# Two transformer blocks on one core: rope scores by half rows, an earlier start of the down projection's weights, and the pooling as shifted sums

## The chip, the cores and the metric

The kernel runs on one core of a Trainium2 chip. The metric is the device time of one execution in microseconds (us). TensorE does the matrix products, VectorE, ScalarE and GpSimd the elementwise work, SyncE starts the weight loads. In the profile these engines are PE (PEld is its load of stationary operands), DVE, ACT, POOL and SP.

## The reference, cut to what matters

256 tokens (and 256 context tokens in the second block) of width 2048 pass a first block (attention of three kinds, then a feed-forward part with a causal convolution) and a second block with a pooling layer and a layer of latent attention (MLA). The parts around the change:

```python
# first block, feed-forward
u = causal_dwconv(h @ w_up, conv_w, conv_b);  gate, up = split(u)
x = x + (silu(gate) * up) @ w_down                     # d_ff 5632
# second block, layer 1, for latent and context tokens each on its own
u, gate = split(h @ w_in)                              # 2048 + 2048
# 4 groups of 512 channels, windows 2, 4, 8, 16, centred, valid positions only
p[t] = mean(u[t - win//2 : t + win - win//2]) - u[t]
y = (einsum(p, w_grp) + b_grp) * scale
out = (y * silu(gate)) @ w_out
# second block, layer 2: 16 heads, 512 keys (context and latent), 256 latent queries
s = (q_nope . k_nope + q_rope . k_rope) * MLA_SCALE    # 128 + 64; k_rope is shared by all heads
o = softmax(s) @ v
# both layers: shift, scale, gate = split(silu(c) @ ada_w + ada_b), for c and c_ctx (adaLN)
```

## The kernel before

Every large product is made of three in fp32r: high by high, high by low and low by high part. Weights come in chunks of two k-tiles by 512 columns (512 KB). A chunk passes a ring of four slots in each of three buffers: SP's DMA writes `raw` (load_chunk, L536), ScalarE rounds it to `hi` (split_hi, L550), VectorE subtracts to get `lo` (split_lo, L554), and TensorE multiplies (by_tokens, L614, with the tokens as the stationary operand; by_channels, L626, with the weights as the stationary operand). VectorE's step frees the raw slot, TensorE's last product (chunks_used) frees the other two. Helpers `his` and `los` issue these steps for a range of chunks; each engine has its own fixed order, written out by hand. The ada_w chunks of the second block's adaLN go through the same raw ring between the others: VectorE adds them into `ada_acc` with four scalar_tensor_tensor steps per chunk (L583; the first steps of a sum are L577), without ScalarE and TensorE. Lists such as DOWN_ORDER and POOL_ORDER hold the order of weight and adaLN chunks. PSUM has eight banks of 128 x 512.

The feed-forward's last up panel is made by up_and_gate (ACT L1328, DVE L1746): ScalarE and VectorE take it out of PSUM with the convolution's taps, multiply by the silu of the gate panel, and split the product into `g_hi` and `g_lo`. Behind it comes the down projection, two loops over two panels of 512 columns, 22 weight chunks a panel, with 16 adaLN chunks spread evenly in each loop. During the second loop ScalarE starts the load of `poolm`, four banded 256 x 256 matrices of the pooling (1 MB).

The pooling layer runs pool_group four times (ACT L1396, DVE L1858, PE L2346), each over 18 weight chunks, W0 to W17 here. W0 to W7 make the u panel, by tokens, in banks 0 to 3. ScalarE copies it to `u` (L1403). W8 and W9 begin the gate panel, by channels, in banks 4 to 7. Then 32 products with `poolm` (L2372) make the windows' means minus u, ScalarE and VectorE split these into `pt_hi` and `pt_lo`, W10 and W11 go on with the gate, W12 and W13 are the group's own weights w_grp on pt, and W14 to W17 end the gate. VectorE adds bias and scale (L1873), ScalarE takes the silu of the gate (L1420), VectorE multiplies (L1889). A group carries 16 adaLN chunks, from behind W4 to behind W15; A7 below is the one behind W7, and A8 to A13 the six that follow it to W14 when counted in the ring. Each group's two adaLN sums are turned by turn_ada on TensorE (L663).

The MLA layer works on pairs of heads, eight times; pair_keys, pair_values (L2506), pair_scores and the others are interleaved over two pairs. The scores of head h and token tile tt have a bank of their own, m = 2 h + tt; each has three products with k_nope (L2519) and three with k_rope (L2521). `kr` holds the rope keys twice, for either head with zeros in the other half of the 128 rows, and so a rope product always has 128 rows. pair_columns (L2543) turns the gated result `om`, pair_out and pair_out_lo (L2041) split it into `om_hi` and `om_lo`.

## Time and profile before

| | us |
| --- | --- |
| median of 3 runs | 2369.81 |
| lowest and highest | 2366.88 and 2371.77 |
| the profiled execution | 2373.02 |
| its span (first to last instruction) | 2370.8 |

The profiled execution's mean granted TensorE clock was 0.994 of full. A row of the timeline is: start, duration, engine, line, operation, output and inputs, shape, count; in brackets the idle time before it and what ended that. A row of the chain of waits is: start, duration, engine and what it worked on.

### The profile page before, as it was taken

The page shows a single profiled execution, that of the slowest core. Times are in us where ns is not written, and L with a number is a line of the kernel's source. Part 1 is how long each engine was busy: PE and PEld are TensorE (multiplying, and loading weights), DVE is VectorE, ACT ScalarE, POOL GpSimd, SP SyncE. Part 2 cuts the span into 40 slices and gives each one's busy share as a digit, 9 for nine tenths or more (in the row PEclk, how much of TensorE's full clock was granted, in tenths as well). Part 3 has the DMA queues.
Part 4 walks back from the last instruction along what each step waited for, and adds up shares of the span by engine and source line. Part 5 has one row for each costly group of instructions (what it writes and reads, how often), then busy time and mean ns, then how long its engine had stood idle before and what let it go on. Part 6 is the DMA issues. An engine that isn't in the chain of part 4 may idle for free.

```text
span 2370.8 us, 30944 instructions
## 1 busy us (share of the span) xinstructions
PE 2310.1 (97%) x11045; PEld 1909.0 (81%) x11045; DVE 1677.0 (71%) x2395; ACT 1045.7 (44%) x1506; POOL 72.5 (3%) x113
## 2 busy tenths in 40 slices
PE   8999999999999999999999999999999899999997
PEld 6778778878778778777788888888788798999976
DVE  5368866588877887677887666758775778665554
ACT  5476555555555555434363222223322634534333
POOL 1021210000000000000000000000000000000000
PEclk9999999999999999999999999999999999999999
DMA  7956544567676767677775554646664357422243
GB/s 242 195 155 197 178 135 150 178 213 226 217 224 210 236 207 232 215 260 230 248 233 169 162 164 145 196 141 197 218 199 153 112 178 215 137 73 65 71 151 133
DMA packets 225513, 430.33 MB, mean 182 GB/s; under 512 B 13799, under 2 KB 38623, under 8 KB 224128
## 3 DMA queue, kind: packets, MB, share of 16 engines
q1 hardware_dynamic: 222112, 418.96, 57.0%
q10 hardware_dynamic: 2720, 9.83, 1.3%
q8 instruction: 66, 1.08, 0.2%
q14 instruction: 39, 0.32, 0.0%
q0 software_dynamic: 576, 0.14, 0.0%
HBM read 426.16 MB, written 2.72 MB: 181 GB/s over the span
## 4 chain that ended last, share of the span: by engine, by line
PE 65%; issue 18%; DVE 6%; DMA 6%; ACT 3%; DVEq 0%; POOL 0%; SPq 0%; ACTq 0%; POOLq 0%
PE ps L614 40%; PE ps L649 10%; PE ps L626 9%; DMA raw<-in_w_down 2%; DVE lo L554 2%; DVE ada_acc L583 2%; ACT hi L550 2%; DMA raw<-in_w_in 2%; DMA raw<-in_w_up 1%; PE ps L2372 1%; PE ps L663 1%; PE ps L2268 1%; DMA xres<-in_x 1%; DVE ustage L1740 1%; ACT ustage L1323 0%
## 5 line engine op out<-in xcount | busy, mean ns | idle before, releaser
L550 ACT ACTIVATE hi<-raw 128x1024 fp32r<-128x1024 f32 x604 | 634.7, 1060 | 1115.3 <-PE ps L614 531.6
L554 DVE TENSOR_TENSOR lo<-raw,hi 128x1024 fp32r<-128x1024 f32 x604 | 731.5, 1223 | 480.7 <-ACT hi L550 477.8
L583 DVE SCALAR_TENSOR_TENSOR ada_acc<-raw,csil,ada_acc 128x512 f32<-128x512 f32 x720 | 492.3, 747 | 4.8 <-DMA raw<-in_ada_w 4.8
L614 PE MATMUL ps<-hi,h_hi 128*128 128x512 f32 x960 | 382.1, 398 | 1.7 <-DVE lo L554 1.7
L614 PE MATMUL ps<-hi,h_lo 128*128 128x512 f32 x960 | 378.8, 395 | 0.0
L614 PE MATMUL ps<-lo,h_hi 128*128 128x512 f32 x960 | 378.8, 395 | 0.0
L614 PE MATMUL ps<-hi,g 128*128 128x512 f32 x704 | 229.1, 401 | 10.9 <-DVE lo L554 10.9
L614 PEld LDWEIGHTS ps<-hi,h_hi 128*128 128x128 f32 x960 | 180.8, 188 | 46.0 <-DVE lo L554 5.3
L614 PEld LDWEIGHTS ps<-hi,h_lo 128*128 128x128 f32 x960 | 180.8, 188 | 42.4
L614 PEld LDWEIGHTS ps<-lo,h_hi 128*128 128x128 f32 x960 | 180.9, 188 | 40.4
L614 PEld LDWEIGHTS ps<-hi,g 128*128 128x128 f32 x704 | 134.0, 190 | 46.2 <-DVE lo L554 8.8
L649 PE MATMUL ps<-hi,h_hi 128*128 128x512 f32 (+1 forms) x352 | 142.2, 404 | 3.1 <-DVE h_lo L764 3.1
L614 PE MATMUL ps<-lo,g 128*128 128x512 f32 x352 | 140.0, 398 | 0.0
L649 PE MATMUL ps<-hi,h_lo 128*128 128x512 f32 (+1 forms) x352 | 136.5, 388 | 0.0
L649 PE MATMUL ps<-lo,h_hi 128*128 128x512 f32 (+1 forms) x352 | 136.4, 388 | 0.0
L614 PE MATMUL ps<-hi,y_rest 128*128 128x512 f32 x384 | 121.9, 396 | 0.0
L614 PE MATMUL ps<-hi,k_hi 128*128 128x448 f32 (+2 forms) x288 | 103.4, 359 | 6.4 <-DVE lo L554 4.5
L614 PE MATMUL ps<-hi,k_lo 128*128 128x448 f32 (+2 forms) x288 | 102.3, 355 | 0.0
L614 PE MATMUL ps<-lo,k_hi 128*128 128x448 f32 (+2 forms) x288 | 102.0, 354 | 0.0
L626 PE MATMUL ps<-h_hi,hi 128*128 128x512 f32 x256 | 102.0, 398 | 0.0
L626 PE MATMUL ps<-h_hi,lo 128*128 128x512 f32 x256 | 101.0, 395 | 0.0
L626 PE MATMUL ps<-h_lo,hi 128*128 128x512 f32 x256 | 101.0, 395 | 0.0
(330 smaller groups left out, 3491.8 us busy)
## 6 DMA issues: line engine op xcount, KB each, us to landing
raw<-in_ada_w SPq DMA_DIRECT2D x192, 512.0 KB, 4.2
raw<-in_w_up SPq DMA_DIRECT2D x176, 512.0 KB, 4.5
raw<-in_w_down SPq DMA_DIRECT2D x88, 512.0 KB, 5.2
raw<-in_w_in SPq DMA_DIRECT2D x84, 512.0 KB, 4.6
raw<-in_pool_w_in SPq DMA_DIRECT2D x64, 512.0 KB, 4.2
raw<-in_mla_w_in SPq DMA_DIRECT2D x56, 448.0 KB, 3.9
raw<-in_w_out SPq DMA_DIRECT2D x32, 512.0 KB, 3.7
raw<-in_pool_w_out SPq DMA_DIRECT2D x32, 512.0 KB, 4.7
```

What stands on the lines that cost most here:

```text
L550: act.activation(hi[:, slot, :, :], raw[:, slot, :, :], ACT.Copy).then_inc(hi_split, 1 + ada)
L554: dve.tensor_tensor(lo[:, slot, :, :], raw[:, slot, :, :], hi[:, slot, :, :].bitcast(F32), ALU.subtract).then_inc(lo_split, 1)
L583: ins = dve.scalar_tensor_tensor(acc, raw[:, slot, k, :], csil[:, v, kt:kt + 1], acc, ALU.mult, ALU.add)
L614: mm = pe.matmul(ps[:, bank, 0:n], tokens(a, kt0 + k, tok), w[:, slot, k, col0:col0 + n], start=first and k == 0 and s == 0, stop=last and ...
L626: mm = pe.matmul(ps[:, bank0 + n, :], w[:, slot, k, n * P:(n + 1) * P], a[:, kt0 + k, :], start=first and k == 0 and s == 0, stop=last and ...
L649: mm = pe.matmul(ps[:, PAIR * half + tok, 0:width], x, w[:, k, :], start=first and k == 0 and s == 0, stop=last and k == nk - 1 and s == 2)
L663: mm = pe.transpose(ps[:, bank + at * P // W, at * P % W:at * P % W + P], ada_acc[:, a, v, q * P:(q + 1) * P], ident)
L1740: ins = dve.scalar_tensor_tensor(conv[which][:, m, back:SEQ], turned_u(m)[:, 0:SEQ - back], cols[:, bass.ds(ch + vec[0] * P + vec[1], 1)], ...
L2268: mm = pe.transpose(turned_u(m)[:, tok * P:(tok + 1) * P], ustage[:, which, tok, m * P:(m + 1) * P], ident)
L2372: mm = pe.matmul(ps[:, m, s * SEQ + c0:(s + 1) * SEQ], u[:, TT * (1 - s) + k, m * P:(m + 1) * P], poolm[:, bass.ds(n, 1), k, c0:].rearrang ...
```

## The change

1. Feed-forward and down projection. In the last up panel ScalarE and VectorE also split the down projection's weight chunks 4, 5 and 6 (DOWN_AHEAD), between their own steps. The adaLN chunks of the down projection begin behind eight weight chunks (DOWN_ADA). Banks of some small transposes move. `poolm` goes; `edges` (32 KB) is loaded in its place.
2. Pooling. The u panels are made by channels; in the first group the first four chunks are done for context and latent tokens in turn, each with 256 columns. ScalarE copies the panel into the padded `upad`, the second half of the channels first. Window sums are made by doubling, each level one add of shifted rows of 4 x (256 and up to 14 more) columns, n+1 levels in group n, and a multiplication of the ends by `edges`: for channels 0 to 255 of the group on VectorE, for the others on GpSimd. VectorE makes mean minus u with one scalar_tensor_tensor per half, ScalarE and VectorE split it. W8 to W13 are gate chunks, W14 and W15 the group's weights, W16 and W17 end the gate. Bias and scale move to ScalarE. From the second group on the u panel waits on TensorE for the first two silus of the group before (gate_silu4).
3. Heads. `kr` is compact: both copies stand in one 128-row tile, head h in rows 64 h to 64 h + 63; four transposes instead of eight. A rope product has 64 rows, and the two heads alternate; m becomes 2 tt + h; all products with k_nope come first, then those with k_rope. pair_columns moves into the middle of pair_values, pair_out ahead of ScalarE's last weight parts, pair_out_lo ahead of pair_v.
4. A semaphore for a small table is merged into another, and clearing `kr` is dropped.

The diff, cut to its core:

```diff
-DOWN_ORDER = turn_order(2 * FT // CK_T, evenly(2 * FT // CK_T, 2 * CH))
+DOWN_ADA = [2 * RING + m * (2 * FT // CK_T - 2 * RING - 2) // (2 * CH) for m in range(2 * CH)]
+DOWN_ORDER = turn_order(2 * FT // CK_T, DOWN_ADA)
+DOWN_AHEAD = 3
...
-        def by_channels(pe, c, slot, a_hi, a_lo, kt0, bank0, first, last, ada=0):
+        def by_channels(pe, c, slot, a_hi, a_lo, kt0, banks, first, last, ada=0, part=slice(0, NT * P), frees=True):
...
+        U_BANKS = [(0, 1, 6, 7)] + [(0, 1, 2, 3)] * (POOL_G - 1)
+        GATE_BANKS = [(2, 3, 4, 5)] + [(4, 5, 6, 7)] * (POOL_G - 1)
...
+        def window_sums(e, n, half, signal):
+
+            step = sum(range(1, n + 1)) + n
+            spans = [(0, SEQ)]
+            for level in range(n, 0, -1):
+                spans.insert(0, (spans[0][0] - 2 ** (level - 1), spans[0][1] + 2 ** (level - 1)))
+            src = upad[:, 2 * half:2 * half + 2, :, :].rearrange("p m s t -> p (m s) t")
+            buffers = windows[half][0], windows_dve2[n] if half == 0 else windows[1][1]
+            for level, (a, b) in enumerate(spans):
+                to = buffers[level % 2]
+                back, ahead = (1, 0) if level == 0 else (2 ** (level - 1), 2 ** (level - 1))
+                if level:
+                    e.wait_ge(signal, step + level)
+                e.tensor_tensor(to[:, :, reach + a:reach + b], src[:, :, reach + a - back:reach + b - back],
+                                src[:, :, reach + a + ahead:reach + b + ahead], ALU.add).then_inc(signal, 1)
+                src = to
+                yield
+            left = POOL_WINDOWS[n] // 2
+            ends = src[:, :, reach:reach + SEQ].rearrange("p r (a l) -> p r a l", l=left)[:, :, 0:SEQ // left:SEQ // left - 1, :]
+            e.wait_ge(signal, step + n + 1)
+            e.tensor_tensor(ends, ends, edges[:, n, :, 0:left].unsqueeze(1).to_broadcast([P, 4, 2, left]), ALU.mult).then_inc(signal, 1)
+            yield
+            pool.wait_ge(g_lo_done, FREE + N_UP)
+            pool.memset(upad[:, :, :, :], 0.0).then_inc(edges_loaded, 1)
...
+            pool.wait_ge(edges_loaded, 17)
+            for n in range(POOL_G):
+                pool.wait_ge(u_ready, 2 * n + 1)
+                for _ in window_sums(pool, n, 1, pool_summed):
+                    pass
...
-                if not last:
+                if last:
+                    his(act, C_DOWN, 0, 0, RING, RING + 1)
+                else:
                     his(act, first, i, step, ahead(CH), ahead(CH + 2))
                 tap_two(n, 1)
-                if not last:
+                if last:
+                    his(act, C_DOWN, 0, 0, RING + 1, RING + DOWN_AHEAD)
+                else:
                     his(act, first, i, step, ahead(CH + 2), ahead(CH + 5))
...
-                    act.dma_start(poolm[:, :, :, :], consts["pool"]).then_inc(poolm_loaded, 16)
+                    act.dma_start(edges[:, :, :, :], consts["edges"]).then_inc(edges_loaded, 16)
...
-                act.activation(u[:, :, :], ps[:, 0:4, :], ACT.Copy).then_inc(u_ready, 1)
-                his(act, C_POOL, i, step, ahead(CH), ahead(CH + 2))
+                act.wait_ge(edges_loaded, 17)
                 act.wait_ge(pt_lo_done, FREE + n)
+                for half in (1, 0):
+                    b0 = U_BANKS[n][2 * half]
+                    act.activation(upad[:, 2 * half:2 * half + 2, :, reach:reach + SEQ],
+                                   ps[:, b0:b0 + 2, :].rearrange("p m (s t) -> p m s t", s=2), ACT.Copy).then_inc(u_ready, 1)
+                his(act, C_POOL, i, step, ahead(CH), ahead(CH + 4))
                 for m in range(4):
-                    act.wait_ge(pooled, n * 4 + m + 1)
-                    act.activation(pt_hi[:, m, :], ps[:, m, :], ACT.Copy).then_inc(pt_hi_done, 1)
+                    act.wait_ge(pooled, n * 2 + m // 2 + 1)
+                    act.activation(pt_hi[:, m, :].rearrange("p (s t) -> p s t", s=2), upad[:, m, :, reach:reach + SEQ], ACT.Copy)\
+                       .then_inc(pt_hi_done, 1)
+                his(act, C_POOL, i, step, ahead(CH + 4), ahead(CH + 8))
+                act.wait_ge(chunks_used, done(CH + 7))
+                act.wait_ge(cols_ready, 5)
+                for m in range(4):
+                    ins = act.activation(y[:, n * 4 + m, :], ps[:, U_BANKS[n][m], :], ACT.Identity,
+                                         scale=col(V_POOL_S, n * 4 + m), bias=col(V_POOL_B, n * 4 + m))
+                ins.then_inc(grouped, 1)
...
+                if last:
+                    los(dve, C_DOWN, 0, 0, RING, RING + 1)
                 older_taps(n, 1)
+                if last:
+                    los(dve, C_DOWN, 0, 0, RING + 1, RING + 2)
                 dve.wait_ge(gate_silu, n + 1)
                 dve.tensor_tensor(product[:, :, :], conv[0], conv[1], ALU.mult).then_inc(gated, 1)
-                if not last:
+                if last:
+                    los(dve, C_DOWN, 0, 0, RING + 2, RING + DOWN_AHEAD)
+                else:
...
-                split(place_of(0) + RING, place_of(CH + 2) + RING)
+                split(place_of(0) + RING, place_of(CH) + RING)
+                dve.wait_ge(u_ready, 2 * n + 2)
+                dve.wait_ge(edges_loaded, 17)
+                sums = window_sums(dve, n, 0, dve_summed)
+                for k in range(3):
+                    for _ in itertools.islice(sums, 2):
+                        pass
+                    split(place_of(CH + k) + RING, place_of(CH + k + 1) + RING)
+                for half, signal in enumerate((dve_summed, pool_summed)):
+                    dve.wait_ge(signal, sums_done(n))
+                    v = upad[:, 2 * half:2 * half + 2, :, reach:reach + SEQ].rearrange("p m s t -> p (m s) t")
+                    dve.scalar_tensor_tensor(v, window_total(n, half)[:, :, reach:reach + SEQ], 1.0 / POOL_WINDOWS[n], v,
+                                             ALU.mult, ALU.subtract).then_inc(pooled, 1)
+                    if half == 0:
+                        split(place_of(CH + 3) + RING, place_of(CH + 4) + RING)
+                dve.wait_ge(pooled, 2 * n + 2)
                 for m in range(4):
                     dve.wait_ge(pt_hi_done, n * 4 + m + 1)
-                    ins = dve.tensor_tensor(pt_lo[:, m, :], ps[:, m, :], pt_hi[:, m, :].bitcast(F32), ALU.subtract)
+                    ins = dve.tensor_tensor(pt_lo[:, m, :].rearrange("p (s t) -> p s t", s=2), upad[:, m, :, reach:reach + SEQ],
+                                            pt_hi[:, m, :].rearrange("p (s t) -> p s t", s=2).bitcast(F32), ALU.subtract)
                 ins.then_inc(pt_lo_done, 1)
...
-                    panel_by_tokens(pe, C_POOL, i, POOL_ORDER, e * POOL_W, h4_hi, h4_lo, streams, W)
+                    pe.wait_ge(gate_silu4, (n - 1) * 4 + 2)
+                    for j in range(CH):
+                        at = C_POOL + place(POOL_ORDER, e * POOL_W + j)
+                        by_channels(pe, i * step + at, at % RING, h4_hi, h4_lo, CK_T * j, U_BANKS[n], j == 0, j == CH - 1, ada_behind(at))
...
-                for j in range(2):
-                    chunk(j, h4_hi, h4_lo, CK_T * j, 4, j == 0, False)
-
-                pe.wait_ge(u_ready, n + 1)
-                if n == 0:
-                    pe.wait_ge(poolm_loaded, 16)
-                for m in range(4):
-                    for s in range(2):
-                        for k in range(TT):
-
-                            c0 = k * (P - max(POOL_WINDOWS) // 2)
-                            mm = pe.matmul(ps[:, m, s * SEQ + c0:(s + 1) * SEQ], u[:, TT * (1 - s) + k, m * P:(m + 1) * P],
-                                           poolm[:, bass.ds(n, 1), k, c0:].rearrange("p a b -> p (a b)"),
-                                           start=k == 0, stop=k == TT - 1)
-                    mm.then_inc(pooled, 1)
-                for j in range(2, 4):
-                    chunk(j, h4_hi, h4_lo, CK_T * j, 4, False, False)
+                for j in range(6):
+                    chunk(j, h4_hi, h4_lo, CK_T * j, GATE_BANKS[n], j == 0, False)
+                pe.wait_ge(u_ready, 2 * n + 2)
                 pe.wait_ge(pt_lo_done, FREE + n + 1)
-                for j in range(4, 6):
-                    chunk(j, pt_hi, pt_lo, CK_T * (j - 4), 0, j == 4, j == 5)
-                for j in range(6, 10):
-                    if j == 8:
+                for j in range(6, 8):
+                    chunk(j, pt_hi, pt_lo, CK_T * (j - 6), U_BANKS[n], j == 6, j == 7)
+                for j in range(8, 10):
+                    if j == 9:
                         pe.wait_ge(grouped, FREE + n + 1)
-                        pe.wait_ge(lo_split, i * step + C_POOL + POOL_ORDER.index((True, (2 * e + 1) * CH - 1)) + RING + 1)
+                        pe.wait_ge(lo_split, i * step + C_POOL + POOL_ORDER.index((True, (2 * e + 2) * CH - 1)) + RING + 1)
                         turn_ada(pe, ada0, 0, 0)
-                    if j == 9:
-                        pe.wait_ge(lo_split, i * step + C_POOL + POOL_ORDER.index((True, (2 * e + 2) * CH - 1)) + RING + 1)
-                        turn_ada(pe, ada0 + 1, 1, 2)
-                    chunk(j, h4_hi, h4_lo, CK_T * (j - 2), 4, False, j == 9)
+                        turn_ada(pe, ada0 + 1, 1, U_BANKS[n][2])
+                    chunk(j, h4_hi, h4_lo, CK_T * (j - 2), GATE_BANKS[n], False, j == 9)
...
-                    for h in range(2):
-                        for i in range(NT):
-                            mm = pe.transpose(ps[:, 4 + h, i * P:(i + 1) * P], kr[:, i, h, :], ident)
+                    for i in range(NT):
+                        mm = pe.transpose(ps[:, 4, i * P:(i + 1) * P], kr[:, i, :, :].rearrange("p h e -> p (h e)"), ident)
...
-                for m in range(4):
-                    if first and m == 2:
+                for tt in range(TT):
+                    q = slice(tt * P, (tt + 1) * P)
+                    if first and tt == 1:
                         pe.wait_ge(v_ready, FREE + 1)
-                    if m == 3:
-                        pe.wait_ge(om_lo_done, FREE + p)
-                    h, q = m // TT, slice(m % TT * P, m % TT * P + P)
-                    for s, (a, k) in enumerate(((qn_hi, kn_hi), (qn_hi, kn_lo), (qn_lo, kn_hi))):
-                        pe.matmul(ps[:, 4 + m, :], a[:, h, q], k[:, h, :], start=s == 0, stop=False)
+                    for h in range(2):
+                        if (tt, h) == (1, 1):
+                            pe.wait_ge(om_lo_done, FREE + p)
+                        for s, (a, k) in enumerate(((qn_hi, kn_hi), (qn_hi, kn_lo), (qn_lo, kn_hi))):
+                            pe.matmul(ps[:, 4 + 2 * tt + h, :], a[:, h, q], k[:, h, :], start=s == 0, stop=False)
+                for tt in range(TT):
+                    q = slice(tt * P, (tt + 1) * P)
                     for s, (a, k) in enumerate(((qr_hi, kr_hi), (qr_hi, kr_lo), (qr_lo, kr_hi))):
-                        mm = pe.matmul(ps[:, 4 + m, :], a[:, q], k[:, h, :], start=False, stop=s == 2)
-                    mm.then_inc(mscored, 1)
+                        for h in range(2):
+                            rows = slice(h * ROPE, (h + 1) * ROPE)
+                            mm = pe.matmul(ps[:, 4 + 2 * tt + h, :], a[rows, q], k[rows, :], start=False, stop=s == 2)
+                            if s == 2:
+                                mm.then_inc(mscored, 1)
...
-                pair_values(i + 1)
-                pair_columns(i)
+                pair_values(i + 1, between=lambda: pair_columns(i))
```

## Rows read from the trace of the kernel before

**Rows 1.** The page's engine line, busy us
```profile
PE 2310.1 (97%) x11045; PEld 1909.0 (81%) x11045; DVE 1677.0 (71%) x2395; ACT 1045.7 (44%) x1506; POOL 72.5 (3%) x113
```

**Rows 2.** Windows: length, PE, PEld, DVE, ACT, POOL, clock, DMA
```profile
1392.96:1500.42 107.46, 107.46 (x482) 87.90 (x481) 73.14 (x97) 25.20 (x27) 0.00 (x0) 1.00 0.54 166
2093.34:2120.94 27.60, 27.60 (x180) 25.34 (x179) 16.86 (x37) 11.27 (x18) 0.00 (x0) 1.00 0.22 66
```

**Rows 3.** Chain of waits in the second pool group
```profile
1404.11 5.31 PE ps L2372 x32
...
1409.42 33.46 PE ps L626 x144
...
1455.80 44.62 PE ps L614 x192
```

**Rows 4.** Timeline of VectorE in the second pool group
```profile
1395.32 2.73 DVE L583 SCALAR_TENSOR_TENSOR ada_acc<-raw,csil,ada_acc 128x512 f32<-128x512 f32 x4
...
1406.80 1.33 DVE L1866 TENSOR_TENSOR pt_lo<-ps,pt_hi 128x512 fp32r<-128x512 f32 x2
...
1428.22 1.22 DVE L554 TENSOR_TENSOR lo<-raw,hi 128x1024 fp32r<-128x1024 f32 x1
...
1436.72 2.97 DVE L1873 TENSOR_SCALAR y<-ps,cols 128x512 f32<-128x512 f32 x4
1439.60 2.36 DVE L554 TENSOR_TENSOR lo<-raw,hi 128x1024 fp32r<-128x1024 f32 x2
```

**Rows 5.** Timeline of ScalarE at the end of that group
```profile
1455.90 1.06 ACT L550 ACTIVATE hi<-raw 128x1024 fp32r<-128x1024 f32 x1 [5.39 <-PE ps L626]
1456.86 1.07 ACT L1420 ACTIVATE u<-ps 128x512 f32<-128x512 f32 x2
```

**Rows 6.** By line, ns (least, median, most); the third beside GpSimd's adds
```profile
L1135 POOL TENSOR_TENSOR stage<-proj,hrs x48: 395/402/2027, 160.3 to 352.1; 128x128 f32<-128x128 f32 x48
...
L1119 POOL TENSOR_TENSOR hss<-hss,head_eps x6: 202/216/218, 131.7 to 303.0; 128x16 f32<-128x16 f32 x5, 128x4 f32<-128x4 f32 x1
...
L583 DVE SCALAR_TENSOR_TENSOR ada_acc<-raw,csil,ada_acc x3: 885/885/887, 243.2 to 244.9; 128x512 f32<-128x512 f32 x3
...
L583 DVE SCALAR_TENSOR_TENSOR ada_acc<-raw,csil,ada_acc x720: 731/746/894, 144.6 to 2003.0; 128x512 f32<-128x512 f32 x180
```

**Rows 7.** Timeline of TensorE in a pair of heads
```profile
2086.93 0.28 PE L2506 MATMUL ps<-hi,ckv_lo 128*128 128x256 f32 x1
2087.05 0.28 PE L2506 MATMUL ps<-hi,ckv_hi 128*128 128x256 f32 x1
...
2088.55 0.40 PE L2521 MATMUL ps<-kr_hi,qr_hi 128*128 128x512 f32 x1
2088.78 0.39 PE L2521 MATMUL ps<-kr_lo,qr_hi 128*128 128x512 f32 x1
```

**Rows 8.** By line: the transposes of the rope keys
```profile
L2457 PE MATMUL ps<-ident,kr x8: 271/272/273, 2032.5 to 2033.3; 128*128 128x128 f32 x8
```

**Rows 9.** Timeline of TensorE behind the last pair of heads
```profile
2268.98 0.51 PE L614 MATMUL ps<-hi,om_hi 128*128 128x512 f32 x1 [1.41 <-DVE om_lo L2041]
```

**Rows 10.** TensorE's timeline, down projection, two longest waits
```profile
983.87 0.77 PE L614 MATMUL ps<-hi,g 128*128 128x512 f32 x1 [4.66 <-DVE lo L554]
...
1057.68 0.50 PE L614 MATMUL ps<-hi,g 128*128 128x512 f32 x1 [2.40 <-DVE lo L554]
```

**Rows 11.** Windows behind those two waits, columns as in rows 2
```profile
984.00:987.20 3.20, 3.20 (x8) 2.53 (x9) 3.20 (x6) 0.17 (x1) 0.00 (x0) 0.51 0.98 413
1058.00:1062.00 4.00, 4.00 (x12) 3.13 (x11) 3.87 (x5) 0.99 (x1) 0.00 (x0) 0.60 0.73 231
```

**Rows 12.** Timeline of VectorE at the start of the down projection
```profile
975.64 3.34 DVE L1740 SCALAR_TENSOR_TENSOR ustage<-ps,cols,ustage 128x255 f32<-128x255 f32 x8 [6.04 <-ACT ustage L1323]
...
982.51 1.22 DVE L554 TENSOR_TENSOR lo<-raw,hi 128x1024 fp32r<-128x1024 f32 x1
```

**Rows 13.** Waits in the down projection: total, times, longest
```profile
ACT hi L550 <- DMA raw<-in_w_down: 67.1, 34, 7.5
```

More of the change, by code:

```diff
@@ L1 @@
+import itertools
 import math
@@ L994, in two_block_kernel, with sums_done, window_total @@
         GATE0 = Q_RANK + KV_RANK + ROPE
+        def window_sums(e, n, half, signal):
[19 more added lines that the diff above has]
+            yield
+        def sums_done(n):
+            return sum(m + 2 for m in range(n + 1))
+        def window_total(n, half):
+            return (windows[half][0], windows_dve2[n] if half == 0 else windows[1][1])[n % 2]
         VECS = vectors(t)
```

147 lines of the change are left out of this document (73 added, 74 removed).

## The prediction

> **What bounds the kernel now.** The page's engine line comes first: TensorE is busy for 97% of the span [rows 1], so only what shortens its work or the waits in front of it can move the end. The stretches that are changed come next, by their busy times: one pool group lasts 107.46 us, TensorE busy in all of it and VectorE in 73.14; one pair of heads lasts 27.60 us, TensorE again busy throughout, VectorE in 16.86 [rows 2]. The chain of waits through a pool group is TensorE alone, from one panel to the next [rows 3]. So in both places a TensorE product that is dropped is a gain of its whole length, and a TensorE wait that is added is a loss of its whole length. The down projection is the exception: there TensorE stands at its start until VectorE delivers a low part, and once more in the middle [rows 10]. The basis is the profiled run: 2373.02 us, 2.2 us of them outside the span; the median of the runs is 3.2 us lower, and that difference is taken off at the end.
>
> **Pooling: what leaves TensorE.** The banded products take 5.31 us in a group [rows 3], four groups alike: −21.2 us. The u panels are made by channels with as many products as before, except for the first four chunks of the first group: there 48 products of 256 columns stand in place of 24 of 512. By the steps of 0.118 and 0.23 us [rows 7] that is 4 x (48 x 0.118 − 24 x 0.23) = +0.6 us; I take +0.4, as the start times are rounded.
>
> **Pooling: the new wait for the silu.** From the second group on the u panel waits for the first two silus of the group before. TensorE now goes from one group to the next without a gap at 1455.80, ScalarE does one high part first (its ring slot comes free only then), and the two silus end at 1457.93 [rows 5]. So TensorE stands for 2.1 us, three times: +6.5 us with the semaphore's delay. Queued behind the wait are the eight chunks of the panel; their parts are split meanwhile, and nobody else waits for them. Bounds: +3.2 (silus ahead of that high part) to +8.
>
> **Pooling: what VectorE and GpSimd get.** Without the products TensorE runs the six gate chunks without a break, 33.46 us [rows 3], counted from T, the end of the u panel. Then it wants the low part of the group's first weight chunk (W14, in the ring's order) and pt_lo. VectorE reaches W14 as follows. It finishes the adaLN chunk behind W7 at T+5.1 (T is 1392.96 in these rows). Then come five low parts, W10 to W14, 5 x 1.14 = 5.7 (two take 2.36 and one 1.22); six adaLN chunks, 15.5 (five by 2.65, which is 2.73 less the overlap with the next step, and one that begins new sums, 2.2); two scalar_tensor_tensor of 1024 columns, 2.5 (priced as the low part, 1.22 for 1024); four pt_lo, 2.64 (0.66 each) [rows 4]. That is T+31.4, and with its window sums, n+1 levels of 1.22 us and 0.2 for the edge in group n, T+32.8, 34.1, 35.4, 36.7. There is a floor beside it: W13's high part needs the slot that W11 frees at T+22.3; adding 1.2 for the high part, 1.14, an adaLN chunk, a scalar_tensor_tensor, pt_lo, another adaLN chunk and W14 gives T+35.0. Against 33.46 TensorE then stands for 1.5, 1.5, 1.9 and 3.2 us: 8.1 in all, if GpSimd costs VectorE nothing. The y with scale and bias leaves VectorE (2.97 us [rows 4]) for ScalarE, which is busy for 25.20 of 107.46 us [rows 2]; that hides it.
>
> **The disputed price: GpSimd beside VectorE.** GpSimd adds the same levels for the other half. Its add of 128 columns takes 0.402 us, of 16 columns 0.216 [rows 6]: a straight line gives 1.98 us for the 1064 of a level, proportion to the long one alone 3.3. Where GpSimd was adding, VectorE's adaLN steps took 0.885 us in place of 0.746, and a GpSimd add stretched up to 2.03 us [rows 6]: each seems to wait for the other, VectorE by 0.14 us for an add of 128 columns. Scaled by columns this is 1.15 us for a level; if VectorE loses whole adds it is 1.98 (or 3.3). Bounds of VectorE's loss per level: 0 and 3.3. I take 1.7, nearer to a whole add than to the scaled delay, as an add of 2 us is longer than the VectorE steps between which it has to fit. The walk above is then later by 1.7 x (n+1): stalls of 1.5 (the floor), 4.1, 7.2 and 10.1, together +22.9 us. With 0 they are 8.1, with 1.15 17.7, with 1.98 25.4, with 3.3 38.4. GpSimd's own sums end before VectorE wants them at about T+25. Net of pooling: −21.2 + 0.4 + 6.5 + 22.9 = **+8.6 us**.
> The Trainium skill, GPSIMD Engine Reference, section 3.1 (Elementwise), gives 4497 ns for a GpSimd add of 2048 fp32 columns against 2293 on VectorE, which makes an estimate of 2.3 us for a level; and SBUF - State Buffer says in its table of terms that the port pair which both engines share is held exclusively for a whole instruction. It speaks against this change: by both, the stalls would be 28.1 and the time 2368.2. The delay of 0.14 us in the rows agrees in kind; no row shows an add of that length.
>
> **Heads.** In a pair the scores are 12 products of 128 rows and 12 rope products, each a step of 0.23 us [rows 7]. After the change the rope products have 64 rows, and neighbours use opposite halves of the rows and different banks. The steps of 0.118 and 0.23 for 256 and 512 columns show that a product's step is the streaming of its columns. No row shows two streams side by side; the bounds are 6 x 0.2275 x 8 pairs = −10.9 us and 0. I take the whole gain, since neighbours share neither rows nor bank, and price changing between the two forms at 0 to 0.16 us (the part of a product's 0.39 us that exceeds its step), twice a pair: +1.3. The eight transposes of the rope keys become four: 0.4 less [rows 8]. In the last pair both score groups now end late, so its softmax starts about 1.1 us later than now, and TensorE already waits for VectorE in that tail [rows 9]: +1.1. The moved steps (pair_columns within the values, pair_out and pair_out_lo earlier) use idle VectorE and ScalarE time, 10.7 and 16.3 us of a pair's 27.6 [rows 2]: nothing. Without that cover each would cost its VectorE step, up to 0.5 us a pair. Net: **−8.9 us**.
> The Trainium skill, TensorEngine Tiling (Array Packing), states that products in different row groups run at the same time, and that changing the tiling drains the engine. By it the gain is whole; by the trace alone it is open. No run here shows it yet.
>
> **Down projection.** At its start TensorE stands for 4.66 us [rows 10], until the low part that VectorE takes up at 982.51, after the last conv taps, the product and g's low part [rows 12]. The change splits three down chunks between those steps, where VectorE is idle for 6.04 us [rows 12], so the wait goes. Behind it the granted clock was 0.51 of full, TensorE's lower level (1.2 GHz), and 8 products took 3.20 us [rows 11] that take 1.84 at 0.23: another 1.4. So −6.1. The second stall, 2.40 us at 1057.68 [rows 10], comes after the 1 MB table for pooling was loaded; 32 KB take its place: −2.4, and −1.2 for the clock behind it (12 products in 4.00 us in place of 2.76 [rows 11]). What is late next is the stream: high parts wait 67.1 us for down chunks in this stretch, 7.5 the longest [rows 13]. The adaLN chunks, 512 KB of SP's queue and 2.65 us of VectorE each, begin four weight chunks later and stand closer, one behind each two weights, so little is left over TensorE's 5.58 us a chunk. I let small stalls take back 3.2 of the 9.7; bounds 0 and 6. Net: **−6.5 us**, between −9.7 and 0 (6 back, and the second stall stays).
>
> **Sum.** +8.6 − 8.9 − 6.5 = −6.8: 2373.0 becomes 2366.2, and with 3.2 off, 2363.0 us.
>
> **Rivals.** (a) GpSimd costs VectorE little, as the smaller ends of [rows 6] have it: stalls of 8.1 and not 22.9, 2348. For it: VectorE's step was longer by 0.14 us only. Against: a GpSimd add stretched to five times its median beside VectorE.
> (b) The halves of the rows don't run together: 10.9 more, 2374, no change. For it: no row shows them together.
> (c) Slower: VectorE is kept out for the whole of each GpSimd level at 3.3 us. The place is the wait before W14 in the third and fourth groups, the price 38.4 us of stalls; above some 2.7 us per level the kernel is slower than before: 2379. For it: 0.402 us for 128 columns. Against: the fixed part that the add of 16 columns shows.
> (d) The earlier down chunks don't do what they say, as their high parts come too late for VectorE's gap: 6.1 more, 2369. Against: the low part at 982.51 started without waiting for its high part [rows 12].
>
> **How the numbers follow.** Chances: forecast 0.40, (a) 0.20, (b) 0.18, (c) 0.15, (d) 0.07. A measurement of this kernel can tell about 0.2%, 4.7 us. The forecast's own range is 2357 to 2369, two thirds of it below 2365.1: faster 0.27 + 0.20 + a little of (d) and (b), 0.52. Slower than 2374.5: most of (c) and half of (b), 0.23. Same: 0.25. The range takes in (a) and (c), 2347 to 2379.
>
> **What would show it.** Right: TensorE without idle time at the start of the down projection, and a full granted clock there; gate chunks of 33.5 us in one piece in each pool group; a wait for VectorE's low part ahead of the group weights that grows from the first group to the fourth; gaps between VectorE's steps while GpSimd adds; 2.1 us between groups; a pair of 26.4 us. Wrong: GpSimd adds of 3 us and more, or VectorE unmoved beside them; rope products that start 0.23 us apart; the wait for pt_lo or for GpSimd's sums in place of W14's low part; a clock that falls in the fourth group's stall, which isn't in the sum.

## The result and the profile after

The changed kernel takes 2396.14 us (median; 2393.66 to 2398.07) beside 2369.24 for the kernel before: 1.0115 times as long, 95% interval 1.0101 to 1.0129. The forecast was 2363.0, with a range of 2347 to 2379; the time lies above it. The profiled execution took 2395.03 us, its span is 2393.2.

The page's engine line and the first line of its chain that ended last answer to [rows 1]. TensorE did 14 us less, and yet the span is longer: it waits.

```profile
PE 2296.1 (96%) x11009; PEld 1891.1 (79%) x11009; DVE 1702.9 (71%) x2401; ACT 1056.3 (44%) x1526; POOL 98.9 (4%) x128
...
PE 59%; issue 19%; DVE 11%; DMA 6%; ACT 4%; DVEq 0%; ACTq 0%; POOL 0%; SPq 0%; POOLq 0%
```

To find the place, both kernels are cut into stages by TensorE's first product of each (the pooling's by the last product of the down projection, 0.23 us earlier). The windows of the kernel before, in order: down projection, pooling, its output and the MLA projections, eight pairs of heads up to the last score, the tail up to the first output product, the output products. Columns as in [rows 2].

```profile
967.02:1236.96 269.94, 259.07 (x1128) 207.02 (x1127) 208.63 (x246) 119.80 (x144) 0.69 (x1) 0.99 0.75 244
1236.96:1671.50 434.54, 433.78 (x1954) 355.11 (x1953) 305.15 (x406) 109.62 (x128) 0.70 (x1) 1.00 0.54 167
1671.50:2044.03 372.53, 362.49 (x1770) 313.38 (x1769) 275.97 (x374) 145.99 (x204) 5.37 (x6) 1.00 0.57 179
2044.03:2258.57 214.54, 214.54 (x1373) 196.78 (x1372) 130.13 (x272) 91.32 (x141) 0.00 (x0) 1.00 0.24 75
2258.57:2268.98 10.41, 7.14 (x54) 5.80 (x52) 6.49 (x18) 3.12 (x9) 0.00 (x0) 1.00 0.20 63
2268.98:2358.09 89.11, 89.11 (x383) 72.26 (x384) 37.91 (x34) 33.15 (x40) 0.00 (x0) 1.00 0.44 152
```

The same windows of the changed kernel:

```profile
967.28:1235.07 267.79, 258.12 (x1128) 204.45 (x1127) 208.25 (x246) 120.07 (x144) 2.62 (x2) 1.00 0.76 242
1235.07:1697.19 462.12, 423.26 (x1922) 344.73 (x1921) 331.67 (x413) 119.81 (x148) 25.24 (x15) 0.98 0.51 157
1697.19:2069.02 371.83, 362.38 (x1766) 313.93 (x1765) 274.55 (x373) 145.81 (x204) 5.38 (x6) 0.99 0.57 180
2069.02:2276.15 207.13, 207.13 (x1372) 186.45 (x1372) 130.25 (x270) 91.53 (x139) 0.00 (x0) 1.00 0.24 75
2276.15:2289.44 13.29, 8.92 (x56) 7.43 (x53) 7.68 (x21) 3.71 (x9) 0.00 (x0) 0.87 0.27 87
2289.44:2380.09 90.65, 90.65 (x383) 73.40 (x384) 37.91 (x34) 33.15 (x40) 0.00 (x0) 0.98 0.44 149
```

Down projection −2.2, pooling +27.6, MLA projections −0.7, pairs of heads −7.4, tail +2.9, output products +1.5: with 0.7 at both ends that is the 22.4 us by which the span grew. Not all of these stand clear of the spread between executions: the down projection's 2.2 and the 0.7 of the MLA projections don't (see the experiments). The loss is in the pooling: TensorE lost its 32 products per group, and in place of 0.8 us without work it now has 38.9.

There are three kinds of wait in a pool group. A gap in brackets is idle time; counted from start to start a wait costs some 0.2 us more. In TensorE's timeline of the changed kernel, fourth group, the first is ahead of gate chunks and of the group's weights:

```profile
1638.43 0.79 PE L634 MATMUL ps<-h_hi,hi 128*128 128x512 f32 x1 [5.04 <-DVE lo L562]
...
1646.77 0.50 PE L634 MATMUL ps<-h_hi,hi 128*128 128x512 f32 x1 [1.03 <-DVE lo L562]
...
1665.81 0.48 PE L634 MATMUL ps<-pt_hi,hi 128*128 128x512 f32 x1 [2.06 <-DVE lo L562]
```

The other two are at the end of the second group, between the two adaLN turns (L672) and ahead of the next panel, and answer to [rows 3] and [rows 5], where TensorE went through without a gap:

```profile
1447.25 1.03 PE L672 MATMUL ps<-ident,ada_acc 128*128 128x128 f32 x8
1451.01 1.97 PE L672 MATMUL ps<-ident,ada_acc 128*128 128x128 f32 x8 [2.73 <-DVE adat L677]
...
1461.43 0.47 PE L634 MATMUL ps<-h_hi,hi 128*128 128x512 f32 x1 [2.38 <-ACT gsilu L1484]
```

VectorE's timeline says why the second turn waits: the take of the first turn (L677, the step on VectorE that reads the turned result from PSUM) stands behind the low part of the chunk that follows, and that waits for its high part.

```profile
1448.59 1.23 DVE L562 TENSOR_TENSOR lo<-raw,hi 128x1024 fp32r<-128x1024 f32 x1 [3.21 <-ACT hi L558]
1449.73 1.22 DVE L677 TENSOR_REDUCE adat<-ps 128x8 f32<-128x1024 f32 x1
```

In the kernel before the two turns lay one weight chunk (5.6 us) apart, which hid the take. In the view of waits of the changed pooling (total, times, longest) the second row below has all four turns; the first has the waits in the gate chunks and group weights:

```profile
PE ps L634 <- DVE lo L562: 18.3, 9, 5.0
...
PEld ps L672 <- DVE adat L677: 14.3, 4, 5.4
```

GpSimd beside VectorE, fourth group, their two timelines of the changed kernel. First GpSimd, then VectorE:

```profile
1624.40 2.11 POOL L1021 TENSOR_TENSOR windows_pool<-upad 128x1080 f32<-128x1080 f32 x1 [108.42 <-ACT upad L1460]
1626.59 7.47 POOL L1021 TENSOR_TENSOR windows_pool<-windows_pool 128x1072 f32<-128x1072 f32 x3
```

```profile
1624.58 10.03 DVE L591 SCALAR_TENSOR_TENSOR ada_acc<-raw,csil,ada_acc 128x512 f32<-128x512 f32 x4
1634.53 1.40 DVE L1021 TENSOR_TENSOR windows_dve<-upad 128x1080 f32<-128x1080 f32 x1
```

Four adaLN steps that take 2.73 us elsewhere [rows 4] take 10.03 while GpSimd makes its four adds: each step is recorded at 2.4 to 2.9 us, and one step gets done for each add. That is 1.8 us lost per level. In the second group the four steps take 6.04 us beside two adds, 1.65 per level:

```profile
1395.90 6.04 DVE L591 SCALAR_TENSOR_TENSOR ada_acc<-raw,csil,ada_acc 128x512 f32<-128x512 f32 x4
```

The longest wait, 5.04 us, is in front of W10. The high part of W10 is done on ScalarE at 1628.99; on VectorE its low part stands behind those four steps and two window sums and begins at 1637.16. The same holds for W11 and the wait of 1.03: its data came late too, but its high part was done at 1639.47 and its low part began at 1645.49, with VectorE busy all the time. ScalarE's rows of W10 and W11, then VectorE's:

```profile
1627.93 1.06 ACT L558 ACTIVATE hi<-raw 128x1024 fp32r<-128x1024 f32 x1 [2.70 <-PE ps L634]
1638.41 1.06 ACT L558 ACTIVATE hi<-raw 128x1024 fp32r<-128x1024 f32 x1 [9.42 <-DMA raw<-in_pool_w_in]
```

```profile
1637.16 1.22 DVE L562 TENSOR_TENSOR lo<-raw,hi 128x1024 fp32r<-128x1024 f32 x1
...
1645.49 1.22 DVE L562 TENSOR_TENSOR lo<-raw,hi 128x1024 fp32r<-128x1024 f32 x1
```

### The profile page after: what moved, and what is told of

Its sections match the earlier page's. It is cut to its first block, busy times and chain, and to the rows that moved or that the text cites. A ratio compares the mean times of both kernels' runs of the same rounds, so it can differ in the third digit from the quotient of the medians.

```text
span 2393.2 us, 30916 instructions
## 1 busy us (share of the span) xinstructions
PE 2296.1 (96%) x11009; PEld 1891.1 (79%) x11009; DVE 1702.9 (71%) x2401; ACT 1056.3 (44%) x1526; POOL 98.9 (4%) x128
## 4 chain that ended last, share of the span: by engine, by line
PE 59%; issue 19%; DVE 11%; DMA 6%; ACT 4%; DVEq 0%; ACTq 0%; POOL 0%; SPq 0%; POOLq 0%
PE ps L622 31%; PE ps L634 12%; PE ps L658 11%; DVE ada_acc L591 5%; DVE lo L562 3%; DMA raw<-in_w_down 3%; ACT hi L558 2%; DMA raw<-in_w_up 1%; DMA raw<-in_w_in 1%; PE ps L672 1%; DVE ustage L1805 1%; PE ps L2344 1%; ACT ustage L1373 0%; DVE pt_lo L1953 0%; PE ps L2196 0%
## 5 line engine op out<-in xcount | busy, mean ns | idle before, releaser
L622 PE MATMUL ps<-hi,h_hi 128*128 128x512 f32 x704 | 280.9, 399 | 2.3 <-DVE lo L562 2.3
L622 PE MATMUL ps<-hi,h_lo 128*128 128x512 f32 x704 | 277.9, 395 | 0.0
L622 PE MATMUL ps<-lo,h_hi 128*128 128x512 f32 x704 | 277.8, 395 | 0.0
L634 PE MATMUL ps<-h_hi,hi 128*128 128x512 f32 (+1 forms) x544 | 210.8, 387 | 18.1 <-DVE lo L562 10.8
L634 PE MATMUL ps<-h_lo,hi 128*128 128x512 f32 (+1 forms) x544 | 208.8, 384 | 0.0
L634 PE MATMUL ps<-h_hi,lo 128*128 128x512 f32 (+1 forms) x544 | 208.6, 383 | 0.0
L622 PEld LDWEIGHTS ps<-hi,h_hi 128*128 128x128 f32 x704 | 132.6, 188 | 35.6 <-DVE lo L562 6.1
L634 PEld LDWEIGHTS ps<-h_hi,hi 128*128 128x128 f32 x544 | 103.7, 191 | 42.9 <-DVE lo L562 13.6
L634 PEld LDWEIGHTS ps<-h_hi,lo 128*128 128x128 f32 x544 | 103.3, 190 | 21.6
L634 PEld LDWEIGHTS ps<-h_lo,hi 128*128 128x128 f32 x544 | 103.5, 190 | 21.0
```

The source lines that it names most:

```text
L622: mm = pe.matmul(ps[:, bank, 0:n], tokens(a, kt0 + k, tok), w[:, slot, k, col0:col0 + n], start=first and k == 0 and s == 0, stop=last and ...
L634: mm = pe.matmul(ps[:, banks[n], part], w[:, slot, k, n * P:(n + 1) * P], a[:, kt0 + k, part], start=first and k == 0 and s == 0, stop=las ...
```

## Experiments

Stage times below are read as above, in us; the kernel before has 269.94 in the down projection and 434.54 in the pooling, the changed one 267.79 and 462.12. Each stage time is that of one profiled execution. The time up to the down projection differs by some 6 us between runs of the changed kernel (960.8 to 967.3) whose edits leave it alone, so stages say more than totals. But a stage has a spread too: the changed down projection, the same in seven of these executions, takes 266.4 to 269.6 us, that of the kernel before 269.0 in the run with the heads alone; the MLA projections take 369.7 to 374.0 in all runs.

**The two turns set free of each other.**

```diff
-        def turn_ada(pe, n, a, bank):
-            pe.wait_ge(ada_taken, n + FREE)
+        def turn_ada(pe, n, a, bank, behind=0):
+            pe.wait_ge(ada_taken, n + FREE - behind)
-                        turn_ada(pe, ada0 + 1, 1, U_BANKS[n][2])
+                        turn_ada(pe, ada0 + 1, 1, U_BANKS[n][2], 1)
```

> The changed kernel, only that the second of the two adaLN turns at a group's end no longer waits for VectorE to take the first (its banks are others). Theory: the stalls of 2.9, 2.9, 2.9 and 5.3 us between the two turns go with the low clock behind them: 14 to 18 us less than the changed kernel, 2377 to 2382. Rival: the next wait of the same place (bias and scale on ScalarE, the adaLN sum on VectorE) takes their place, and less than 5 us are won.

2375.24 us, 20.9 less than the changed kernel; the pooling takes 446.42, 15.7 less. The view of waits has no row for adat any more, and no other took its place. So this wait, which stands nowhere in the prediction, is the largest part of the miss; the other 5 us lie in stages that this edit doesn't touch (in the profiled executions 4.5 of them ahead of the down projection). With the turns free the kernel is still slower than before, 1.0025 times (1.0011 to 1.0039).

**The silu's wait left out in the third and fourth group.**

```diff
-                    pe.wait_ge(gate_silu4, (n - 1) * 4 + 2)
+                    if n == 1:
+                        pe.wait_ge(gate_silu4, (n - 1) * 4 + 2)
```

> The changed kernel with the adaLN turns freed of each other as before and, in the third and fourth group, without the wait for the silu of the group before (their banks differ from it). Theory: two of the three stalls of 2.54 us go with the low clock behind them, 5 to 8 us less than with freed turns alone; the pooling stage takes 439 to 442 us, still more than the 434.5 of before, since the waits in the gate chunks beside the window sums stay (some 21 us against the 21.2 us of products that were dropped). Rival: the panel then waits for its own parts on VectorE instead, and less than 2 us are won.

2369.84 us, 1.0001 times the kernel before (0.9989 to 1.0013); pooling 437.98, 8.4 less than with free turns alone. Two waits of 2.4 us make some 5 of that; most of the rest is time at the low clock, which fell behind three waits of the pooling in the run with free turns and behind one here. What is left, 3.4 us more than before, is the waits in the gate chunks (20 us), the one silu wait that stays (2.4) and the low clock behind the longest wait, against the products that went.

**GpSimd's sums left out.**

```diff
-                for _ in window_sums(pool, n, 1, pool_summed):
-                    pass
+                for level in range(n + 2):
+                    pool.memset(windows[1][0][:, n % 4, level * 8:level * 8 + 8], 0.0).then_inc(pool_summed, 1)
...
-                    dve.scalar_tensor_tensor(v, window_total(n, half)[:, :, reach:reach + SEQ], 1.0 / POOL_WINDOWS[n], v,
+                    dve.scalar_tensor_tensor(v, window_total(n, 0)[:, :, reach:reach + SEQ], 1.0 / POOL_WINDOWS[n], v,
```

> The changed kernel with GpSimd's window sums left out (the second half of each group's channels takes VectorE's sums, so this part of the output is another). Theory: VectorE loses 1.7 to 1.9 us with each of GpSimd's 14 adds, 1.5 us of which per group is covered: 12 to 17 us less than the changed kernel, 2379 to 2384. Rival: GpSimd costs little and the stalls in the gate chunks come from VectorE's own sums: less than 4 us less.

2385.01 us, 11.1 less, and not 12 to 17; pooling 452.36, 9.8 less. In VectorE's timeline of this kernel the four steps are back at their length:

```profile
1623.29 2.74 DVE L591 SCALAR_TENSOR_TENSOR ada_acc<-raw,csil,ada_acc 128x512 f32<-128x512 f32 x4
1625.94 1.27 DVE L1021 TENSOR_TENSOR windows_dve<-upad 128x1080 f32<-128x1080 f32 x1
```

TensorE's waits ahead of gate chunks and group weights are 1.7, 1.7, 1.6 and 2.7 us here, 7.7 in all, where the sum with a free GpSimd gave 8.1. So the mechanism holds. The gain is smaller than the 12.3 us by which the waits shrank, since in this run the clock fell behind all three silu waits, some 1.4 us each, while the fall behind the fourth group's long wait is gone with that wait.

**All sums on VectorE**, on top of the free turns and silu.

```diff
-                sums = window_sums(dve, n, 0, dve_summed)
+                sums, sums2 = window_sums(dve, n, 0, dve_summed), window_sums(dve, n, 1, pool_summed)
                 for k in range(3):
                     for _ in itertools.islice(sums, 2):
                         pass
+                    for _ in itertools.islice(sums2, 2):
+                        pass
```

> The changed kernel with freed adaLN turns and without the silu's wait in the third and fourth group, and with all window sums on VectorE. Theory: a level costs VectorE 1.22 us for the second half's channels in place of 1.7 to 1.9 us of being kept out, so the waits in the gate chunks shrink a little: the pooling stage takes 433 to 437 us in place of 438.0, and the whole 2362 to 2367. Rival: VectorE's own work is heavier than being kept out, and the stage is longer than 438.

2367.44 us, just above the expected range; pooling 436.30, 1.7 less than with GpSimd's help and within it. The waits ahead of gate chunks and group weights add up to some 16 us, against 20 with GpSimd's help; a fall of the clock behind one of them in the third group takes back part of that. The difference of the two stage times is small for one execution each; the 4 us of waits are the firmer sign. A second engine that keeps the first one out for longer than the first would need is no help.

**The heads alone** (part 3 of the diff on the kernel before).

> The kernel before with part 3 (heads) alone. Theory: rope products of the two heads start in pairs, six steps of 0.23 us instead of twelve in a pair of heads, and its period falls from 27.6 to 26.6 us; the tail behind the last pair gives 4 us back, since both score groups end late and the granted clock falls there. Together 4 to 5.5 us less than before, 2364 to 2366. Rival: the low clock in that tail comes from something else in the changed kernel; then the tail costs about 1.5 us only and the time is 2361 to 2363.

2364.58 us, 0.9979 times the kernel before (0.9968 to 0.9989). Pairs of heads 207.11, tail 11.64, output products 90.65: 4.7 less than before in the three together, as expected. But the parts aren't those of the theory: in the tail itself the clock is at full here, and it costs 1.2 us; in the changed kernel, with 13.29 us, the tail's clock was 0.87. The clock behind the tail is low here too, as it is in all nine profiled executions with the new heads (90.65 to 91.02 us of output products). It was so as well, with 91.01 us, in one of five with the heads of the kernel before; what makes it fall there is left open.

**Rope products by head, and on the same rows.**

```diff
-                    for s, (a, k) in enumerate(((qr_hi, kr_hi), (qr_hi, kr_lo), (qr_lo, kr_hi))):
-                        for h in range(2):
+                    for h in range(2):
+                        for s, (a, k) in enumerate(((qr_hi, kr_hi), (qr_hi, kr_lo), (qr_lo, kr_hi))):
```

> The changed kernel with the rope products of one head behind each other instead of alternating, so that neighbours use the same half of the rows. Theory: it is the alternation that lets two run together; without it all twelve of a pair start 0.23 us apart, the period of a pair goes from 26.65 to 27.8 to 28 us, and the whole is 9 to 11 us longer than the changed kernel. Rival: 64 rows alone make a product shorter; then the period stays within 0.3 us of 26.65.

2388.53 us, and the pairs take 207.17 us: no change in the pairs, so the theory that neighbours must alternate falls. The rival of short products needed a test of its own:

```diff
-                            rows = slice(h * ROPE, (h + 1) * ROPE)
+                            rows = slice(0, ROPE)
```

> The changed kernel with the rope products of both heads on rows 0 to 63 (the second head uses the first head's rope part, so this part of the output is another). Theory: it is the opposite halves of the rows that let two products run side by side; on the same half all twelve start 0.23 us apart, and a pair of heads takes 27.9 to 28.1 us in place of 26.65. Rival: a product of 64 rows takes half the time by itself; then the period stays within 0.3 us of 26.65.

2400.23 us; the pairs take 218.15, 11.0 more, 8 x 6 x 0.23. TensorE's timelines: the changed kernel, then the order by head, then the same rows.

```profile
2114.69 0.39 PE L2583 MATMUL ps<-kn_hi,qn_lo 128*128 128x512 f32 x1
2115.01 0.50 PE L2589 MATMUL ps<-kr_hi,qr_hi 64*128 64x512 f32 x2
2115.34 0.40 PE L2589 MATMUL ps<-kr_lo,qr_hi 64*128 64x512 f32 x2
2115.57 0.39 PE L2589 MATMUL ps<-kr_hi,qr_lo 64*128 64x512 f32 x2
...
2116.27 0.39 PE L2589 MATMUL ps<-kr_hi,qr_lo 64*128 64x512 f32 x2
2116.59 0.44 PE L622 MATMUL ps<-hi,cq_hi 128*128 128x384 f32 x1
2116.87 0.34 PE L622 MATMUL ps<-lo,cq_hi 128*128 128x384 f32 x1
2117.05 0.34 PE L622 MATMUL ps<-hi,cq_lo 128*128 128x384 f32 x1
```

```profile
2108.49 0.50 PE L2589 MATMUL ps<-kr_hi,qr_hi 64*128 64x512 f32 x2
2108.82 0.40 PE L2589 MATMUL ps<-kr_lo,qr_hi 64*128 64x512 f32 x2
2109.06 0.40 PE L2589 MATMUL ps<-kr_hi,qr_lo 64*128 64x512 f32 x2
```

```profile
2111.72 0.63 PE L2589 MATMUL ps<-kr_lo,qr_hi 64*128 64x512 f32 x2
2112.19 0.61 PE L2589 MATMUL ps<-kr_hi,qr_lo 64*128 64x512 f32 x2
```

In the first two, two products lie within one product's time (0.40 us for both), and the next two start 0.23 later; on the same rows two take 0.63. So it is the halves of the rows that run side by side. The second fence shows more: in program order three products of one head stand ahead of the other head's first, and both heads' first still start together.

The first fence also has the price of changing between the two forms: a product that follows the other form starts 0.32 us behind it in place of 0.23, and its own step is 0.10 longer (0.33 in place of 0.23, 0.28 in place of 0.18). Two changes in a pair are 0.4 us. The run on the same rows agrees: its products start 0.23 apart as in the kernel before, and yet a pair takes 28.02 us in place of 27.58.

**The down projection alone, and spread.** Part 1 alone, then with the adaLN chunks wider apart and the 1 MB table loaded at the start of the pooling:

```diff
-DOWN_ADA = [2 * RING + m * (2 * FT // CK_T - 2 * RING - 2) // (2 * CH) for m in range(2 * CH)]
+DOWN_ADA = [2 * RING - 1 + m * 36 // (2 * CH) for m in range(2 * CH)]
```

> The kernel before with part 1 (earlier down chunks, adaLN chunks from the eighth weight chunk on) alone; the 1 MB table is still loaded. Theory: the first stall of 4.66 us and the low clock behind it go, 6 us, and the denser adaLN chunks give 3 to 6 back in small stalls: 1 to 3 us less than before. Rival: the small stalls come from the pooling's changes of banks and constants; then 5 to 6 us less than before.

> The kernel before with the earlier down chunks, the adaLN chunks of the down projection spread wider (from the seventh weight chunk, 36 weight chunks for 16 in place of 34), and the 1 MB table loaded at the start of the pooling instead of within the down projection. Theory: what ate the gain there were the table's load and the denser adaLN chunks, so the stage takes 263 to 266 us in place of 269.9. Rival: three early chunks only move the waiting for the stream, which is short by itself; then the stage stays at 268 to 270.

2370.0 us (1.001 times the kernel before, 1.000 to 1.002) and 2368.57 (0.9992, 0.9978 to 1.0006); the stage takes 269.94 and 270.62. Neither the order nor the table is what ate the gain: with either the stage is as long as before.

**Lighter adaLN chunks**, without and with the earlier down chunks:

```diff
-                          lambda m: rows(t["ada_w_2"][0], m % CH, (i * 2 + ADA_DOWN + m // CH) * W, W))
+                          lambda m: rows(t["ada_w_2"][0], m % CH, (i * 2 + ADA_DOWN + m // CH) * W, W // 4))
```

> The kernel before, with only a quarter of each adaLN chunk loaded in the down projection (128 of 512 columns; VectorE works on all columns, the rest is left from the slot's chunk before, so the output is another). Theory: the small stalls in the down projection are waits for the bytes of the stream, so they go, and only the first stall with the low clock behind it stays: the stage takes 259 to 264 us in place of 269.9. Rival: they come from the ring's order or from VectorE; then it stays at 268 to 270.

> The same lighter adaLN chunks with the earlier down chunks and the adaLN chunks from the eighth weight chunk on (the output is another, as in the run before). Theory: where the stream isn't the bound, the earlier chunks are worth what the prediction gave them: 5 to 7 us less than with the lighter chunks alone, 254 to 258 for the stage. Rival: the earlier chunks are worth little even so; then less than 3 us.

One execution each: the stage takes 262.45 and 258.73. TensorE's waits in the stage (total, times, longest), in the kernel before, in the changed kernel, with lighter chunks, and with lighter and earlier ones:

```profile
PE ps L614 <- DVE lo L554: 10.9, 9, 4.7
```

```profile
PE ps L622 <- DVE lo L562: 9.7, 15, 1.2
```

```profile
PE ps L614 <- DVE lo L554: 6.0, 3, 4.7
```

```profile
PE ps L616 <- DVE lo L556: 4.3, 5, 1.2
```

With a quarter of the adaLN bytes all but the first stall shrink, from 6.2 to 1.3 us, and 7.5 us of the stage go with them, while VectorE's work is the same: the stream is the bound there. The second stall of [rows 10] is gone too, though the 1 MB table is loaded as before; so the table alone was not its cause. The earlier chunks are worth 3.7 us even then, which is between what the two sides expected; with one execution each that part isn't settled.

**A version without the new pooling**: heads, the spread down projection, the old pooling, rope products ahead of the others in a pair.

> The kernel before with the heads' part and the down projection as in the run with wider spread, the pooling by products kept, and the rope products put ahead of the others in a pair, so that the first token tile's scores end six products earlier. Theory: the tail behind the last pair is back at 10.4 us in place of 11.6 to 13.3, without a low clock behind it, and the pair's period stays at 26.65: the stage of the heads and all behind it 3 to 4 us shorter than with the heads' part alone, 2355 to 2361 in all. Rival: with the rope products first, TensorE waits for the results of the pair before (om's low part), and the period rises by 0.5 us or more.

2360.36 us, 0.9948 times the kernel before (0.9930 to 0.9965), the fastest version. But not for the reason given: the tail's waits shrank by 0.45 us only, the clock fell behind it as before, and the pairs, tail and output products together took 311.5 us against 309.4 with the heads alone. Its profiled execution, 2367.36, was the longest of its runs, so its stages don't tell where the median's gain of 9.8 us lies. The heads alone gave 4.7 in their three stages, in a run of their own; the rest is not explained.

## Why the prediction was wrong

- **Basis and dropped products: right.** TensorE was the bound, and 21.2 us of products went from the pooling.
- **The step that failed: the two adaLN turns, put one behind the other and priced at nothing.** The part on pooling counted every product, but didn't follow the turns that were moved past a gate chunk, nor the take on VectorE that this chunk had hidden. TensorE stood 2.7, 2.7, 2.7 and 5.1 us between the turns; freed, the stage was 15.7 us shorter. By the prediction's own sum this alone turns a gain of 6.8 us into a loss of 8.9.
- **GpSimd beside VectorE: right in size, wrong in place.** The price of 1.7 us per level was measured as 1.65 and 1.8, and a level takes GpSimd 1.96 to 2.7 us. From start to start the waits in gate chunks and group weights come to 1.7, 3.4, 6.3 and 8.6 us, 20 in all, where 22.9 was in the sum. (The walk's 34.1, 35.4 and 36.7 are 34.0, 35.3 and 36.5 by its own prices, which changes little.) But they aren't in front of W14 alone: from the second group on there is one in front of W10, the longest (5.04) four chunks ahead of W14, as W10's low part stood on VectorE behind the adaLN steps that were held up and two window sums. So rival (a) falls, and so does (c): the kernel is slower, as (c) had it, but not by its mechanism. The Trainium skill (SBUF — State Buffer, Terms) says that one of the two engines holds the port pair they share for a whole instruction. The trace agrees: beside adds of 2.1 to 2.7 us a VectorE step takes 2.4 to 2.9 us in place of 0.7. The estimate of 2.3 us for a level that the prediction worked out from the Trainium skill (GPSIMD Engine Reference, 3.1 Elementwise) fits the adds, 1.96 to 2.7 us. As VectorE's loss per level it is too much, since one step gets done for each add; the prediction's 1.7 was nearer.
- **The silu's wait: right, 2.4 us each in place of 2.1.** What the sum left out is the granted clock. In the changed kernel it stayed at full behind the three silu waits, but fell behind three of the four turns and behind the wait in the fourth group, which the prediction named as a sign of being wrong; from the steps that were longer there (0.43 us in place of 0.23 for a product, 1.97 in place of 1.09 for a turn) this is, as an estimate, 7 us of the pooling's 27.6. The windows of the changed kernel at the place of the down projection's first stall before, behind a turn, behind the wait in the fourth group and behind the tail:

```profile
984.00:987.20 3.20, 3.20 (x15) 2.59 (x14) 3.20 (x5) 0.62 (x1) 1.92 (x1) 1.00 0.98 401
1451.00:1455.00 4.00, 3.99 (x16) 3.58 (x17) 1.23 (x1) 0.00 (x0) 0.00 (x0) 0.64 0.40 126
1638.00:1642.00 4.00, 3.57 (x9) 2.85 (x10) 3.97 (x7) 1.06 (x1) 0.00 (x0) 0.57 0.55 142
2289.40:2293.00 3.60, 3.56 (x10) 2.82 (x11) 0.00 (x0) 0.00 (x0) 0.00 (x0) 0.61 0.61 255
```

- **Heads: mechanism right, size off.** Rival (b) is excluded. The pairs gained 7.4 us and not 9.6: a period is 26.65 us in place of 27.58. The term that was too small is the change between the two forms: by the run on the same rows 0.44 us in a pair, 3.5 in eight, where 1.3 was taken, and this is about the 2.2 that is missing. The tail cost 2.9 us in place of 1.1; 1.6 of that came with a fall of the clock in the tail that the run with the heads alone doesn't show. The low clock behind the tail cost 1.5 more.
- **Down projection: the first stall went, the stream took it back.** The first window above is at the full 2.4 GHz with 15 products where [rows 11] has 8 at the lower level, as predicted, so (d) falls. But a wait of 0.7 to 2.0 us comes 27 to 28 us into the stage in all seven executions with this edit. The stage gained 2.2 us in the profiled execution, and 0.3 to 3.6 over the seven: of the 9.7 that went, 7.5 came back in small waits by this difference, where 3.2 was taken and 6 was the bound. The runs with lighter adaLN chunks show that bytes, not the order, set these.

Pooling 19.0, heads with tail and output 5.5, down projection 4.3 us above the prediction: these are the 28.8 us between the 2366.2 forecast and the 2395.0 of the profiled execution.

## What to carry to other kernels

When steps are moved closer together, write down for each pair of them what lay between and whose latency it hid; a semaphore that counts two uses of different buffers makes the second wait for the first. Before work is given to a second engine, ask what it takes from the first: here a helper's add of 2.2 us kept VectorE out for longer than the 1.2 us that the add takes on VectorE itself. An earlier start of a stage gains only as far as the stream behind it has room.

## What was not expected of the hardware

Products on opposite halves of the rows run side by side even when three of one half stand in a row in program order: the two heads' first products, of 0.49 us each, are both done within 0.50 us. Going in or out of the half-row form costs 0.2 us each time. While VectorE's adaLN steps and GpSimd's adds both have work, one step gets done for each add. The granted clock falls behind some waits of 2.4 us and not behind others of the same length (the three silu waits of the changed kernel left it at full, the same waits with GpSimd idle did not).
